# The second feed-forward's input projection as seven block products per hidden tile in place of eight

### Which function is being tuned?

```python
def _swiglu(x, w_in, w_out):
    gate, up = jnp.split(x @ w_in, 2, axis=-1)
    return (jax.nn.silu(gate) * up) @ w_out
...
h = x + 0.5 * _swiglu(_rms_norm(x, p['g_ffn1']), p['w_ffn1_in'], p['w_ffn1_out'])
...   # state-space branch, sparse attention, mixing by w_out
h = h + 0.5 * _swiglu(_rms_norm(h, p['g_ffn2']), p['w_ffn2_in'], p['w_ffn2_out'])
```

### Which lines change?

A Strassen-like scheme (the form of Winograd) replaces the eight block products of a hidden tile. The input dimension is cut in two, the tokens in two, and gate and up are the two columns of the block matrix. The seven products take, per half of the input dimension, combined weights and combined activations, and VectorE puts the seven results together to gate and up. Sums of the weight blocks don't depend on the data: during the first feed-forward GpSimd's queue loads the four blocks of each of the 22 tiles, VectorE makes four additions (`weight_sums`), and GpSimd's queue stores the four sums to memory, from where the second feed-forward loads them in place of four of its pieces. Combined activations (`cross_sums`) are made when the mixer's output projection ends. GpSimd's state-space products, which ran in the first feed-forward, move behind the weight transfers.

```diff
+        XC = (0, 1, 4, 5, 2, 3, 6)
+        BANK = (0, 1, 2, 3, 0, 1, 3)
...
+            def product(f, p, high_ready, low_ready, block_wait=None):
+
+                pe.wait_ge(s["hi_done"], high_ready)
+                order = (0, 2, 1) if block_wait is not None else (0, 1, 2)
+                for n in order:
+                    a, x = ((high_slot(p), xc_high), (high_slot(p), xc_low), (low_slot(p), xc_high))[n]
+                    if n == 2:
+                        pe.wait_ge(s["lo_done"], low_ready)
+                    for k in range(4):
+                        if block_wait is not None and n < 2:
+                            block_wait(n, k)
+                        ins = pe.matmul(bank_of(f, p), a[:, k, :], x[:, XC[p], k, :], start=(n == 0 and k == 0 and p < 4),
+                                        stop=(n == order[2] and k == 3), skip_group_check=True)
+                ins.then_inc(s["unit_done"], 1)
...
+            def fused_tile(g, f, r=None):
+
+                def at(value, step):
+                    return value if r is None else r * (2 * step) + value
+                for p in range(7):
+                    if p == 0 and f < 2 and r is None:
+                        pe.wait_ge(s["ffn_ev"], FE0 + FFN_TILES + 7 + f)
+                    elif p == 0:
+                        pe.wait_ge(s["combined"], at(combined_at(f - 2, "up0"), 7))
+                        if r is None and f < GROUPS[g][0] + 2:
+                            pe.wait_ge(s["out_scaled"], DK * g - 1 + f % 2)
+                    if p == 4:
+                        pe.wait_ge(s["first_out"], at(f + 1, 1))
+                    if p == 2 and f == 1 and r is None:
+                        pe.wait_ge(s["sqrt_done"], 2)
+                    if p == 5:
+                        pe.wait_ge(s["combined"], at(combined_at(f, "v"), 7))
+                    if p == 6:
+                        pe.wait_ge(s["combined"], at(combined_at(f, "up1"), 7))
+                    split = split_at(g, f, p // 2) if r is None else U1 + 4 * f + DK * g + p // 2 + 1
+                    product(f, p, at(split, 4), at(FE0 + split, 4), first_blocks(p) if f == 0 and r is None else None)
+                    if f == 0 and p == 3 and r is None:
+                        norm_sum(2, 6)
...
+            def first_blocks(p):
+
+                def body(n, k):
+                    block, cross = (block_low_at, cross_low_at) if n else (block_at, cross_at)
+                    ready = (block(k), cross(k), cross(k + 4), cross(k + 4), block(k + 4), block(k + 4), cross(k + 4))[p]
+                    pe.wait_ge(s["xn_low" if n else "xn_high"], ready)
+                return body
...
+            def tile_high_pair(g, f, q):
+
+                act_e.wait_ge(raw_sem(f, q), raw_tile_at(g, f, q))
+                if f > GROUPS[g][0] or (g and q >= 2):
+                    act_e.wait_ge(s["unit_done"], product_at(f_group(f - 1), f - 1, min(2 * q + 1, 6)))
+                elif g:
+                    act_e.wait_ge(s["unit_done"], product_at(g, f, 0) - 2 + q)
+                elif q < 3:
+                    act_e.wait_ge(s["unit_done"], U1 - (1, 2, 0)[q])
+                act_e.activation(high_pair(q), raw_pair(f, q), ACT.Copy).then_inc(s["hi_done"], 1)
...
+            def cross_sums(j):
+
+                dve.wait_ge(s["x_scaled"], X0 + j + 1)
+                if j < 4:
+                    tt(xdiff[:, j, :], side(xs_block(j), 0), side(xs_block(j), 1), ALU.subtract).then_inc(s["sums_done"], 1)
+                    return
+                c = cross(j - 4)
+                dve.wait_ge(s["sums_done"], 4 * FK + j - 3)
+                link(tt(c[:, 0, :], side(xs_block(j), 1), xdiff[:, j - 4, :], ALU.add))
+                tt(c[:, 1, :], side(xs_block(j - 4), 1), side(xs_block(j), 1), ALU.subtract)
+                tt(c[:, 2, :], side(xs_block(j), 0), c[:, 0, :], ALU.subtract).then_inc(s["sums_done"], 1)
...
+            def tile_low_pair(g, f, q):
+
+                dve.wait_ge(s["hi_done"], split_at(g, f, q))
+                tt(low_pair(q), raw_pair(f, q), high_pair(q).bitcast(F32), ALU.subtract).then_inc(s["lo_done"], 1)
...
+            def combine(g, f):
+
+                dve.wait_ge(s["unit_done"], product_at(g, f, 2))
+                dve.wait_ge(s["first_out"], f + 1)
+                tt(mid[:, 1, :], bank_of(f, 2), mid[:, 0, :], ALU.subtract).then_inc(s["combined"], 1)
+                dve.wait_ge(s["combined"], combined_at(f, "u"))
+                tt(mid[:, 2, :], mid[:, 1, :], bank_of(f, 1), ALU.subtract).then_inc(s["combined"], 1)
+
+            def combine_up1(g, f):
+                dve.wait_ge(s["unit_done"], product_at(g, f, 3))
+                dve.wait_ge(s["combined"], combined_at(f, "v"))
+                tt(side(up, 1), mid[:, 2, :], bank_of(f, 3), ALU.add).then_inc(s["combined"], 1)
+
+            def combine_gate(g, f):
+                dve.wait_ge(s["unit_done"], product_at(g, f, 4))
+                tt(side(sg[:, f % 2, :], 0), bank_of(f, 4), side(rstd, 0), ALU.mult).then_inc(s["combined"], 1)
+                dve.wait_ge(s["unit_done"], product_at(g, f, 5))
+                tt(side(sg[:, f % 2, :], 1), bank_of(f, 5), mid[:, 1, :], ALU.subtract).then_inc(s["combined"], 1)
+                dve.wait_ge(s["combined"], combined_at(f, "gate1"))
+                tt(side(sg[:, f % 2, :], 1), side(sg[:, f % 2, :], 1), side(rstd, 1), ALU.mult).then_inc(s["combined"], 1)
+
+            def combine_up0(g, f):
+                dve.wait_ge(s["unit_done"], product_at(g, f, 6))
+                tt(side(up, 0), mid[:, 1, :], bank_of(f, 6), ALU.add).then_inc(s["combined"], 1)
...
+                def weight_sums(c):
+
+                    dve.wait_ge(s["sums_in"], 64 * (c + 1))
+                    l0, l1, g0, g1 = [sum_part(c, n) for n in range(4)]
+                    tt(l1, l0, l1, ALU.add).then_inc(s["sums_done"], 1)
+                    tt(l0, l0, g0, ALU.add).then_inc(s["sums_done"], 1)
+                    dve.wait_ge(s["sums_done"], 4 * c + 1)
+                    tt(g0, g0, l1, ALU.add).then_inc(s["sums_done"], 1)
+                    dve.wait_ge(s["sums_done"], 4 * c + 3)
+                    tt(g1, g1, g0, ALU.add).then_inc(s["sums_done"], 1)
...
+                                    if f0 == 8 or (f0 == 0 and lo):
+                                        weight_sums(2 * lo + j + (10 if f0 else -2))
...
+                        for k in range(DK):
+                            out_tile(k // 4, k % 4, u0, True)
+                            if k % 2:
+                                weight_sums((18 if f0 else 6) + k // 2)
...
+            def sum_loads(c):
+
+                if c:
+                    pool.wait_ge(s["sums_in"], 64 * c)
+                if c >= 2:
+                    pool.wait_ge(s["sums_out"], 64 * (c - 1))
+                for n, piece in enumerate((lift(0, c), lift(1, c), gate(0, c), gate(1, c))):
+                    pool.dma_start(sum_part(c, n), piece).then_inc(s["sums_in"], 16)
+
+            def sum_stores(c):
+
+                pool.wait_ge(s["sums_done"], 4 * c + 4)
+                for n in range(4):
+                    pool.dma_start(scr_w[(2, 0, 1, 3)[n], c], sum_part(c, n)).then_inc(s["sums_out"], 16)
...
+            sum_loads(0)
+            for c in range(FK):
+                if c < FK - 1:
+                    sum_loads(c + 1)
+                if c == FK - 4:
+                    pool.wait_ge(s["s5_scalars"], 2)
+                    pool.wait_ge(s["early_act"], 1)
+                if c >= FK - 4:
+                    for k in range(2):
+                        lag_product(2 * (c - FK + 4) + k, 2 * (c - FK + 4) + k)
+                sum_stores(c)
...
+            def piece(f, p):
+                if p in (0, 4, 6):
+                    c0, k0 = P * f + (FF if p == 6 else 0), 4 if p else 0
+                    return w_in[:, k0:k0 + 4, c0:c0 + P]
+                return scr_w[(None, 0, 1, 2, None, 3)[p], f]
+
+            def load_pair(g, f, q):
+                for p in range(2 * q, min(2 * q + 2, 7)):
+                    sp.dma_start(raw_slot(f, p), piece(f, p)).then_inc(raw_sem(f, q), 16)
...
```

More of the change, by code:

```diff
@@ L196, in build @@
             g_high2 = rounded(over, "g_high2", [P, NT])
+        with ExitStack() as over:
+            xc_high = rounded(over, "xc_high", [P, 7, 4, HALF])
+            xdiff = over.enter_context(nc.sbuf_tensor("xdiff", [P, 4, HALF], F32))
+            skip(over, "over_ffn", 25600 - 2 * DK * NT)
+            out_part = over.enter_context(nc.sbuf_tensor("out_part", [P, 2, NT], F32))
+            square_sum = over.enter_context(nc.sbuf_tensor("square_sum", [P, NT], F32))
+        with ExitStack() as over:
+            skip(over, "over_ffn2", 25600)
+            xcross = over.enter_context(nc.sbuf_tensor("xcross", [P, 2, 3, HALF], F32))
         ga_high = (ga_high0, ga_high1)
@@ L414, in ffn_plan @@
                 u, tl, g_ = u + 2 * m, tl + m, g_ + m
-                yield "out", f0, m, u, tl, FK * which + g_
```

(281 more changed lines are left out.)

276 lines of the change are left out of this document (187 added, 89 removed).

### What did one profiled run look like?

The page is one execution under the profiler, slowest core; times in us unless marked ns, Lnnn a source line. Parts: engine busy times, 40 slices in busy tenths (PEclk is TensorE's granted clock), DMA queues, the critical chain, the costliest instruction groups (busy, mean ns, idle before and its releaser), DMA issues.

```text
span 1450.0 us, 28752 instructions
## 1 busy us (share of the span) xinstructions
PE 1376.6 (95%) x11422; PEld 1289.9 (89%) x11422; DVE 654.6 (45%) x1093; ACT 495.6 (34%) x720; POOL 265.2 (18%) x325
## 2 busy tenths in 40 slices
PE   6999999999999899997999888899999999999996
PEld 5999999999987678875999777689999999999996
DVE  4333333434352226975987423245533443343344
ACT  5332222212232221244877432332432222222234
POOL 4000000288205002022667422100000000000000
PEclk9999999999997999999999999999999999999998
DMA  9522232333234363234222669663233322233221
GB/s 135 154 82 87 80 89 87 90 90 89 66 108 67 81 88 98 49 109 77 73 59 85 216 213 348 200 209 88 73 102 87 87 88 87 87 87 88 80 66 62
DMA packets 228818, 152.62 MB, mean 105 GB/s; under 512 B 27425, under 2 KB 209833, under 8 KB 228730
## 3 DMA queue, kind: packets, MB, share of 16 engines
q1 hardware_dynamic: 200512, 121.07, 28.9%
q0 software_dynamic: 7728, 19.97, 5.6%
q10 hardware_dynamic: 20490, 10.36, 3.3%
HBM read 141.85 MB, written 8.34 MB: 104 GB/s over the span
## 4 chain that ended last, share of the span: by engine, by line
PE 90%; DVE 3%; ACT 3%; issue 2%; DMA 1%; SPq 1%; ACTq 0%; DVEq 0%
PE ps L642 58%; PE ps L622 9%; PE ps L1036 3%; PE ps L1052 3%; PE ps L1153 3%; PE ps L1122 2%; PE ps L1205 1%; DVE uv L2139 1%; PE ps L1184 1%; PE ps L819 1%; PE ps L1067 1%; PE ps L926 1%; PE ps L1076 1%; PE ps L922 1%; PE ps L807 0%
## 5 line engine op out<-in xcount | busy, mean ns | idle before, releaser
L1778 DVE TENSOR_TENSOR w_low<-wraw,w_high 128x1024 fp32r<-128x1024 f32 x144 | 179.5, 1247 | 319.1 <-ACT w_high L1268 319.1
L1268 ACT ACTIVATE w_high<-wraw 128x1024 fp32r<-128x1024 f32 x144 | 152.6, 1060 | 443.3 <-PE ps L642 438.8
L642 PE MATMUL ps<-hn_high,w_high 128*128 128x272 f32 x1408 | 292.1, 289 | 2.9 <-DVE w_low L1778 2.9
L642 PE MATMUL ps<-hn_high,w_low 128*128 128x272 f32 x1408 | 291.9, 289 | 0.0
L642 PE MATMUL ps<-hn_low,w_high 128*128 128x272 f32 x1408 | 290.7, 288 | 0.0
L642 PEld LDWEIGHTS ps<-hn_high,w_high 128*128 128x128 f32 x1408 | 222.2, 189 | 3.1 <-issue 3.0
L642 PEld LDWEIGHTS ps<-hn_low,w_high 128*128 128x128 f32 x1408 | 221.8, 189 | 0.0
L642 PEld LDWEIGHTS ps<-hn_high,w_low 128*128 128x128 f32 x1408 | 220.2, 189 | 0.0
L642 PE MATMUL ps<-act_high,w_high 128*128 128x272 f32 x832 | 173.1, 289 | 3.4 <-DVE act_low L1778 1.9
L642 PE MATMUL ps<-act_high,w_low 128*128 128x272 f32 x832 | 172.0, 288 | 0.0
L642 PE MATMUL ps<-act_low,w_high 128*128 128x272 f32 x832 | 171.7, 288 | 0.0
(11 more groups left out here) (364 smaller groups left out, 1801.0 us busy)
## 6 DMA issues: line engine op xcount, KB each, us to landing
wraw<-in_w_ffn_in SPq DMA_DIRECT2D x88, 512.0 KB, 3.9
wraw<-in_w_ffn_out SPq DMA_DIRECT2D x32, 512.0 KB, 3.8
wslot<-in_w_in SPq DMA_DIRECT2D x16, 512.0 KB, 3.8
wraw<-in_w_ffn_out SPq DMA_DIRECT2D x16, 384.0 KB, 3.4
wslot<-in_w_in SPq DMA_DIRECT2D x4, 1024.0 KB, 5.6
wslot<-in_w_s_glu SPq DMA_DIRECT2D x16, 256.0 KB, 3.0
biasmem<-in_cache_k SPq DMA_DIRECT2D x16, 256.0 KB, 4.4
biasmem<-in_cache_k POOLq DMA_DIRECT2D x16, 256.0 KB, 5.1
```

The lines of the kernel that those rows point to most:

```text
L642: ins = pe.matmul(ps[:, bank + h, 0:HALF], a[:, w_at, k, :], x[:, lo_at(k) if x is x_lo else k, h * HALF:(h + 1) * HALF], start=(k == 0 an ...
L1268: act_e.activation(wh[:, j % 2, :, :], wraw[:, j, :, :], ACT.Copy).then_inc(s["hi_done"], 1)
L1778: return dve.tensor_tensor(o, a, b, op)
```

### How fast was the old version?

| what | value |
|---|---|
| time, median of 3 runs | 1456.93 us |
| span of the profiled execution | 1450.0 us |
| TensorE busy | 1376.6 us, 95% |
| VectorE busy | 654.6 us, 45% |
| ScalarE busy | 495.6 us, 34% |
| GpSimd busy | 265.2 us, 18% |
| matmuls of the split products in the chain that ended last | 58% of the span |
| DMA, mean over the span; highest of 40 slices | 105 GB/s; 348 GB/s |

### What was predicted before the run?

The prediction took TensorE to bound the stage. Its terms were 33 us saved, less 4 at the entry and 1 for transfers: net 28 us, giving 1429 us, range 1417 to 1450.

### What happened to the run time?

The edit saved 1.0% of the run time.

The kernel takes 1435.52 us, the median of 8 runs (1430.55 to 1442.77), and the kernel before 1450.38 us in runs beside it (8 runs, 1442.55 to 1458.88): a ratio of 0.9895, 95% interval 0.9866 to 0.9924. That is some 15 us, where 28 were forecast.

A forecast was written before the change was run, and what follows sets the result against it.

The forecast's parts named there:

- gain of 28 us: Whole kernel: 33 us saved on TensorE, less 4 at the second feed-forward's entry and 1 for transfers.
- Faster by over 1%: Whole kernel: outcome given a chance of 0.74, against 0.17 for within 1% and 0.09 for slower by over 1%.
- 264 fewer matmuls of 0.125 us are worth 33 us, all on the path: Second feed-forward's input projection: 84 matmuls for 96 per hidden tile, over 22 tiles, saving 33 us of TensorE time.
- Some 4 us are lost at the entry of the second feed-forward: Second feed-forward's entry: last activation blocks are scaled, combined and split behind the mixer's last unit, losing some 4 us.
- VectorE has 8.3 us of work in a tile of 10.5 and delays nothing: Second feed-forward: VectorE's subtractions, combinations and passes take about 8.3 us per 10.5 us tile; the steady state should hold.
- The additions and transfers fit into the first feed-forward at perhaps 1 us: First feed-forward: 88 VectorE additions, 54 us, and 22 MiB each way fit, at perhaps 1 us lost.
- The rate: First feed-forward: weight-sum transfers add about 175 GB/s over the present 86; one slice shows 348, so they fit.
- A round of loads and stores on GpSimd longer than a tile: First feed-forward: rounds of 14 us or more per 12 us tile cost 55 us, ending near 1480 us.

### Why was the prediction right, and its gain twice too large?

**The cause of the measured outcome.** The change saves 27.7 us in the mixer's output projection and the second feed-forward and loses 13.5 in the first feed-forward, most of it because on GpSimd's queue the stores and loads of the last four weight blocks stand in turn with that engine's state-space products. With the products put behind the last store, and nothing else changed, the kernel took 1423.09 us, 0.9813 of the kernel before (interval 0.9775 to 0.9851), where the change as made gives 1435.52 us and 0.9895 (0.9866 to 0.9924); TensorE's wait of 8.3 us near 340 us was gone, and the first feed-forward ended 8.9 us earlier.

**The time came out closer than the gain, by luck.** The forecast of 1429 us takes its gain of 28 us from 1456.93, the median of three runs; over eight runs the kernel before took 1450.38. From there the same gain would have given 1422 us. The gain was 13 us too large, and the time only 6.5 too small, because the base was 6.5 too high. "Faster by over 1%" came out by little, too: the ratio is 0.9895, and its interval reaches past 0.99.

**264 fewer matmuls of 0.125 us are worth 33 us, all on the path: right.** The mixer's output projection and the second feed-forward together shrank from 451.0 to 423.3 us. With the transfers and additions of the first feed-forward left out, the kernel took 1422.31 us, 28.7 less than the 1450.96 of the kernel before beside it; in its trace the same two stages are 25.8 us shorter and the stretch before them, which the change doesn't touch, 2.9.

**Some 4 us are lost at the entry of the second feed-forward: right in kind, 2 us too few.** From 1046.66 to 1071.69 us TensorE made 144 matmuls of the products and the norm's four (0.92 us); at 0.1255 us (84.37 us for 672) the 144 are 18.1 us, so 6.0 us were lost. Of these 4.0 are waits, 2.2 of them on the copy of the second tile's first result, which ScalarE does behind the first tile's gate, and that gate waited for a reciprocal of 3.55 us. The granted clock in 1047 to 1072 us was 0.94. The 33 us less these 6.0 are 27, and 27.7 were measured.

**VectorE has 8.3 us of work in a tile of 10.5 and delays nothing: right.** It was busy for 66.34 us in 84 us of eight tiles, 8.3 us a tile, and TensorE did not wait there.

**The additions and transfers fit into the first feed-forward at perhaps 1 us: this term was mis-sized; it was 13.5 us.** The rate was right: at 253 GB/s and a DMA share of 0.81 TensorE was busy 141.00 of 141 us. The order was overlooked. The forecast counted bytes and VectorE's additions, and took no account of the nine products. The account of the change has them move behind the weight transfers, but the diff puts two of them between the load and the store of each of the last four blocks, eight in all. A pair of products took 11.4 us, and with it a round of load, products and store took 20.7 and 22.1 us, where a block is due every 12; the store behind them left 19 us after its sums were ready, the next load into its buffer waited for it, VectorE stood 11.9 us before the additions, and TensorE 8.3 us. The clock then cost more: 24 matmuls took 5.45 us in the 6 us behind the wait, where they take 3.0 at full pace, 2.4 us. A further 1.7 us were lost near 50 us to a wait on a weight tile, which was gone when the first blocks' loads came three units later; about 1 us is spread.

**A round of loads and stores on GpSimd longer than a tile, named as the strongest way to slower: the right engine, for another reason.** It was to happen in all 22 rounds for the landing times, at 5.1 us for a transfer and 14 or more for a round. In the changed kernel GpSimd's loads landed after 4.0 us and its stores after 3.5 (medians). Without products between, the last rounds took 11.6 and 11.2 us and kept up, if barely, with the 12 us of a tile: a store issued at 304.77 us let its buffer's load go at 312.28, and the additions at 325.91 found it landed.

**What stays open.** Moving the products saved 12.4 us between the two medians, and 16.9 between the two profiled executions. Of these 8.9 lie in the first feed-forward and 7.5 in the stretch from there to the mixer's output projection, which the move doesn't touch: 547.6 us with the products moved, 555.1 with them between, 554.3 before, 551.4 with the transfers left out. About half of it is one wait of TensorE amid the matmuls of the sparse attention's logits, for which the profile shows no releaser; in the kernel before, with the change as made, and with the products moved it reads:

```profile
PE ps L982 <- issue: 4.3, 1, 4.3
```

```profile
PE ps L1213 <- issue: 4.5, 1, 4.5
```

```profile
PE ps L1213 <- issue: 0.8, 1, 0.8
```

As the kernel before has it too, the place of the products doesn't explain it; what does is not known. The intervals of the two ratios, 0.003 and 0.004 to either side, cover the 3.5 us by which the medians differ beyond the first feed-forward, and no run tells whether they are more than scatter. Moving the products also took them from beside VectorE's additions; what that alone gave back no run shows, and by the durations in the trace it is estimated below at 1.6 us of the 8.3.

### What carries over to other kernels?

Before work is handed to an idle engine's queue, read that queue as a list in order: a transfer issued behind a 5 us calculation starts 5 us later, and with two buffers the delay goes round through store, load and the consumer. Counting bytes and busy shares shows that the work fits, not that it arrives; lay the period of the slowest round beside the period at which its result is due, for the last rounds too, where something else is fitted in. A scheme that trades matmuls for additions can keep its gain in every steady tile with VectorE at 80%, as here, if each addition has been placed where its input is ready.

### What did the runs show of the hardware?

After the wait of 8.3 us the granted clock was 0.52 in 343 to 349 us, the lower of its two levels (1.2 of 2.4 GHz), and 1.00 in 349 to 355; after a wait of 1.5 us at 401 us, in the kernel with the products moved, it stayed at 1.00. The columns are those of the stretches above:

```profile
343.00:349.00 6.00, 5.45 (x24) 5.46 (x25) 5.19 (x4) 0.66 (x1) 5.69 (x9) 0.52 0.68 213
349.00:355.00 6.00, 6.00 (x50) 6.00 (x49) 1.22 (x1) 1.57 (x2) 5.77 (x8) 1.00 0.42 140
```

The Trainium skill (TensorE: Matmul & The Clock Gate, Part 1: The HAM clock gate) says that an idle TensorE falls to half its clock and that activity releases it; the trace agrees.

VectorE and GpSimd slowed each other. The four additions of one block (the first line from the change as made, beside GpSimd's products; the second with the products moved):

```profile
289.20 5.07 DVE L2130 TENSOR_TENSOR sums_even<-sums_even 128x512 f32<-128x512 f32 x4
```

```profile
289.55 2.61 DVE L2127 TENSOR_TENSOR sums_even<-sums_even 128x512 f32<-128x512 f32 x4
```

The Trainium skill (SBUF — State Buffer, SBUF: two separate sides) says that an operation of VectorE with two inputs in SBUF and one of GpSimd that reads SBUF take the same ports in turn, an instruction at a time. The trace agrees that both inputs in SBUF are what suffers: the product of the gate with an input in PSUM took 0.71 us beside GpSimd's products (at 361.17 and 385.05 us), as without them, while the split of the activations, with both inputs in SBUF, took 1.21 and 1.10 us (at 362.60 and 386.49) in place of 0.73. GpSimd suffers too: a step of its products (line 2020) took 0.74 us at 362.49 and 1.72 at 371.79, beside a split of weights. In the late block the additions took 4.2 us (337.51 to 341.67) for 2.6, so an estimate of 1.6 of TensorE's 8.3 us came from this.
